# Channel-major input blocks of 512 tokens, with no transposes, in the input stage of a hybrid decoder block

**Profile.** One profiled execution on the slowest core, in us unless ns is written; L12 is line 12 of the kernel. 1 busy time (PEld: TensorE's weight loads), 2 busy tenths in 40 slices (PEclk: granted clock), 3 DMA queues, 4 the chain that ended last, 5 costly groups with the idle time before them and its releaser, 6 DMA issues.

```text
span 966.6 us, 16234 instructions; the slowest of 8 cores (965.6 to 966.6 us)
## 1 busy us (share of the span) xinstructions
PE 929.2 (96%) x5306; PEld 494.1 (51%) x5306; DVE 615.7 (64%) x860; ACT 357.0 (37%) x630; POOL 48.8 (5%) x67
## 2 busy tenths in 40 slices
PE   2899999999999999999999999999999999999997
PEld 1457867486776544444444444444444444444443
DVE  4796155678777534434477559965797569844587
ACT  4785167545677322222223331013200330023443
POOL 2211110102000000000000000000000000000000
PEclk9999999999999999999999999999999999999999
DMA  8973331411531980102097613131040405050034
GB/s 232 324 230 67 44 67 23 66 18 14 68 41 22 153 233 7 22 1 44 4 222 155 104 18 60 29 58 31 12 77 11 77 1 88 1 87 1 30 153 167
DMA packets 37823, 74.01 MB, mean 77 GB/s; under 512 B 22000, under 2 KB 22000, under 8 KB 35696
## 3 DMA queue, kind: packets, MB, share of 16 engines
q0 software_dynamic: 10368, 32.08, 22.3%
q1 hardware_dynamic: 27376, 40.90, 14.0%
HBM read 92.47 MB, written 8.39 MB: 104 GB/s over the span
## 4 chain that ended last, share of the span: by engine, by line
PE 91%; ACT 3%; DMA 2%; issue 2%; DVE 2%; SPq 0%; DVEq 0%; ACTq 0%; POOLq 0%
PE psf L475 51%; PE psf L735 15%; PE psf L519 8%; PE psf L523 6%; PE psf L530 3%; PE psf L601 1%; DMA arena<-w_in 1%; DMA arena<-xh 1%; PE psf L553 1%; PE psf L667 1%; ACT arena L817 1%; PE psf L595 1%; PE psf L615 1%; PE psf L633 1%; PE psf L650 1%
## 5 line engine op out<-in xcount | busy, mean ns | idle before, releaser
L475 PE MATMUL psf<-arena 128*128 128x512 bf16 x2304 | 498.4, 379 | 0.0
L475 PEld LDWEIGHTS psf<-arena 128*128 128x128 bf16 x2304 | 225.2, 98 | 270.9
L934 ACT ACTIVATE arena<-psf 128x512 f32<-128x512 f32 x128 | 76.4, 597 | 289.2 <-PE psf L475 272.0
L1122 DVE SCALAR_TENSOR_TENSOR arena<-psf,arena 128x512 f32<-128x512 f32 x200 | 144.9, 748 | 22.9 <-PE psf L475 10.5
L1131 DVE SCALAR_TENSOR_TENSOR arena<-psf,arena 128x512 bf16<-128x512 f32 x128 | 87.1, 690 | 96.5 <-ACT arena L934 96.5
L735 PE MATMUL psf<-arena 128*128 128x512 bf16 x672 | 145.5, 379 | 0.3
L519 PE MATMUL psf<-arena 128*128 128x512 bf16 (+1 forms) x480 | 113.6, 378 | 3.6 <-DMA arena<-w_in 3.0
L735 PEld LDWEIGHTS psf<-arena 128*128 128x128 bf16 x672 | 65.5, 98 | 80.3 <-issue 1.7
L1095 DVE TENSOR_TENSOR arena<-psf,arena 128x512 f32<-128x512 f32 x64 | 44.3, 692 | 96.6 <-PE psf L475 96.6
L923 ACT ACTIVATE arena<-psf 128x512 f32<-128x512 f32 x64 | 38.1, 597 | 118.4 <-PE psf L475 118.4
L894 ACT ACTIVATE arena<-arena 128x512 bf16<-128x512 f32 (+1 forms) x98 | 59.8, 618 | 29.6 <-DVE arena L1057 19.0
(11 more groups left out here) (84 smaller groups left out, 572.5 us busy)
## 6 DMA issues: line engine op xcount, KB each, us to landing
arena<-xh SPq DMA_DIRECT2D x48, 512.0 KB, 12.4
arena<-w_m POOLq DMA_DIRECT2D x16, 1024.0 KB, 11.2
arena<-w_in POOLq DMA_DIRECT2D x20, 512.0 KB, 9.9
y<-arena SPq DMA_DIRECT2D x15, 512.0 KB, 2.6
arena<-w_out POOLq DMA_DIRECT2D x1, 2048.0 KB, 18.2
arena<-btab SPq DMA_DIRECT2D x3, 512.0 KB, 4.2
arena<-w_po POOLq DMA_DIRECT2D x4, 384.0 KB, 6.3
arena<-gmix_b SPq DMA_DIRECT2D x1, 512.0 KB, 9.0
```

The costliest lines, as they stand in the source:

```text
L475: inst = pe.matmul(o, lhsT=l, rhs=r, start=i == 0, stop=i == len(pairs) - 1)
L934: act.activation(out=rtmp[no % 2], in_=w512(ps), func=AF.Relu).then_inc(relu_done, 1)
L1122: dve.scalar_tensor_tensor(out=hbuf[s][:, hs], in0=w512(full(dve, key)), scalar=r2[:, s:s + 1], in1=hbuf[s][:, hs], op0=ALU.mult, op1=ALU. ...
```

**Starting point.**

| what | before |
|---|---|
| median time of 3 runs | 968.53 us (968.51 to 969.0) |
| time of the profiled execution | 968.28 us |
| its span on the slowest core | 966.6 us |
| PE busy | 929.2 us (96%) |
| DVE busy | 615.7 us (64%) |
| ACT busy | 357.0 us (37%) |
| POOL busy | 48.8 us (5%) |
| DMA moved | 74.01 MB |

**Computes.**

```python
u = _rmsnorm(x, norm_mix_g)                       # x * rsqrt(mean(x*x) + 1e-6) * g, over 1024 channels
z = einsum('bsd,dn->bsn', u, w_in)                # q, k, v, pz, ga, gp
a = _attention_branch(q, k, v)                    # three head groups, (window, dilation) = (128,1), (512,4), (2048,16)
p = _pool_branch(pz, w_grp, scale)                # trailing means over 2, 4, 8, 16 tokens
merged = sigmoid(ga) * (a @ w_att_out) + sigmoid(gp) * (p @ w_pool_out)
h = x + merged @ w_out
h = h + square(relu(_rmsnorm(h, norm_mlp_g) @ w_mlp_in)) @ w_mlp_out
return _rmsnorm(h, norm_final_g)
```

**Patch.** The host hands the input over channel-major: eight blocks of 512 tokens (four own, four of the halo), each as 128 partitions by 8 x 512 numbers, so that partition p holds channels p, 128 + p, and so on. A block is loaded in four pieces of 128 x 1024 (two channel groups of 512 tokens), and the own tokens are handed over once more, token-major, for the later residual. The transposes and the copies out of them are gone. ScalarE writes the squares of a piece out in fp32. For block 0 TensorE adds them over the channels with eight fp32 matmuls against a matrix filled with 1/1024; for the other blocks GpSimd adds the four pieces (three additions), VectorE folds the two halves of the sum, and one fp32 matmul follows. The result stands in every partition of a PSUM bank. ScalarE turns it in place, by ln and exp over 128 x 512, into the inverse root, and VectorE writes `u` straight into `uT` or `uTh`, 512 columns at a time, as x * gain (one number per partition) * inverse root. The chains of a block run side by side: for each channel group one matmul of each chain, behind a semaphore for that piece of `u`. The next block's mean-square matmul stands after the sixth piece in the groups of blocks 1 and 2, and ahead of the first chains of the others.

```diff
+V_MAIN = v_pairs(2, 16, 32)
 LAST_IN = v_pairs(2, 0, 16) + [("kh", 1, 0, 3), ("kh", 1, 1, 3)] + v_pairs(1, 0, 4)
-def input_order():
-    out = [("tr", i) for i in range(4)]
-    for T in range(8):
-        chains = group_chains_in(T)
-        tiles = [("tr", 4 * T + 4 + s) for s in range(4)] if T < 7 else []
-        out += [chains[0]] + tiles[0:2] + [chains[1]] + tiles[2:3] + [chains[2]] + tiles[3:4] + [chains[3]]
-    return out + LAST_IN
-SQUARES = {0: ([4, 6], [8]), 1: ([10, 12], [14]), 6: ([], []), 7: ([], [])}
-for T in range(2, 6):
-    SQUARES[T] = ([4 * T + 8], [4 * T + 10])
-NORMS = {0: ([4, 5], [6], [7], []), 1: ([8, 9], [10, 11], [12], [13, 14])}
-for T in range(2, 7):
-    NORMS[T] = ([], [4 * T + 7], [4 * T + 8] if T < 6 else [], [4 * T + 9, 4 * T + 10] if T < 6 else [])
+def block_chains(b):
+    if b < 4:
+        return [(what, 2, c, b) for what in ("k", "q") for c in range(2)]
+    return [("kh", 2, c, b - 4) for c in range(2)]
+def input_steps():
+    out = [("ms", 0), (block_chains(0)[0:2], None), (block_chains(0)[2:4], None), ("ms", 1)]
+    out += [(block_chains(1), 2), (block_chains(2), 3), (block_chains(3), None)]
+    out += [V_MAIN[0], ("ms", 4), V_MAIN[1], V_MAIN[2]]
+    for b in (4, 5):
+        out += [(block_chains(b), None), V_MAIN[2 * b - 5], ("ms", b + 1), V_MAIN[2 * b - 4]]
+    out += [(block_chains(6), None), ("ms", 7), V_MAIN[7]]
+    return out + [(block_chains(7), None)] + LAST_IN
...
-        xs = [V(144 + 4 * i if i < 6 else 182 + 4 * (i - 6), 4 * KB) for i in range(NX)]
-        xn = [V(168 + 2 * i, 2 * KB, BF16) for i in range(NXN)]
-        gmix_b = V(176, 4 * KB)
-        junk_a = V(180, 2 * KB, BF16)
+        xs = [V(144 + 4 * i, 4 * KB) for i in range(NX)]
+        sq = [V(188 + 4 * i, 4 * KB) for i in range(4)]
+        sq_sum = V(204, 2 * KB)
...
+        def u_ready(e, b, kc=7):
+            if kc == 7:
+                emptied(e, [("ms", b)])
+            else:
+                e.wait_ge(u_done, 7 * b + kc + 1)
+        def x_slot_free(e, i):
+            u_ready(e, i // 4, 2 * (i % 4) + 1)
...
-            def turned(e_key, tiles, no, done):
-                pbv = claim(pe, e_key)[:, :].bitcast(BF16)
-                pe.wait_ge(done, no + 1)
+            def mean_squares(b):
+                ps = claim(pe, ("ms", b))
+                if b == 0:
+                    pe.wait_ge(mean_w_set, 1)
+                    for kc in range(8):
+                        if kc % 2 == 0:
+                            pe.wait_ge(squared, kc // 2 + 1)
+                        inst = pe.matmul(ps[:, :], lhsT=mean_w, rhs=sq[kc // 2][:, (kc % 2) * 512:(kc % 2 + 1) * 512],
+                                         start=kc == 0, stop=kc == 7)
+                else:
+                    pe.wait_ge(sq_folded, b)
+                    inst = pe.matmul(ps[:, :], lhsT=mean_w, rhs=sq_sum, start=True, stop=True)
+                inst.then_inc(ps_full[at["ms", b][0]], 1)
+            def group(keys, next_ms):
+                for key in keys:
+                    claim(pe, key)
+                    loaded(pe, W_OF[key[0]](key))
+                b = keys[0][3] + (4 if keys[0][0] == "kh" else 0)
                 for kc in range(8):
-                    inst = pe.transpose(pbv[:, kc * 128:(kc + 1) * 128], tiles[no % len(tiles)][:, kc * 128:(kc + 1) * 128], ident_b)
-                inst.then_inc(ps_full[at[e_key][0]], 1)
-            pe.wait_ge(ident_in, 16)
-            for n, key in enumerate(INPUT):
-                if key[0] == "tr":
-                    turned(key, xn, key[1], xn_done)
-                    continue
-                if key[0] in ("k", "kh") and key[1:3] == (2, 0):
-                    T = key[3] + (4 if key[0] == "kh" else 0)
-                    emptied(pe, [("tr", 4 * T + s) for s in range(4)])
-                elif key == ("v", 2, 0, 2):
-                    emptied(pe, [("tr", i) for i in range(16, 32)])
-                chain(key, 0, chain_shape(key)[0])
+                    u_ready(pe, b, kc)
+                    for kind, gi, c, T in keys:
+                        u = uTh if kind == "kh" else uT
+                        inst = pe.matmul(psf[at[kind, gi, c, T][0]][:, 0:512], lhsT=w_at[W_OF[kind]((kind, gi))][:, kc, c * 128:(c + 1) * 128],
+                                         rhs=u[:, kc, T * 512:(T + 1) * 512], start=kc == 0, stop=kc == 7)
+                        if kc == 7:
+                            inst.then_inc(ps_full[at[kind, gi, c, T][0]], 1)
+                    if kc == 5 and next_ms:
+                        mean_squares(next_ms)
...
-            def square(i):
+            def square(b, q):
+                i = 4 * b + q
                 act.wait_ge(x_in[i % NX], 16 * (i // NX + 1))
-                if i:
-                    act.wait_ge(squared, i)
-                act.activation(out=junk_a, in_=xs[i % NX], func=AF.Square, accum_out=ss[:, i:i + 1]).then_inc(squared, 1)
-            def one_over_root(i):
-                act.wait_ge(squared, i + 2)
-                act.activation(out=rs[:, i:i + 2], in_=ss[:, i:i + 2], func=AF.Ln, scale=1.0 / 1024.0, bias=eps_c).then_inc(logged, 1)
-                act.wait_ge(logged, i // 2 + 1)
-                act.activation(out=rstd[:, i:i + 2], in_=rs[:, i:i + 2], func=AF.Exp, scale=-0.5).then_inc(rstd_done, 1)
+                if b == 1 and q == 0:
+                    full(act, ("ms", 0))
+                elif b > 1 and q < 3:
+                    act.wait_ge(sq_added, 3 * (b - 2) + q + 1)
+                elif b > 1:
+                    act.wait_ge(sq_folded, b - 1)
+                act.activation(out=sq[q], in_=xs[i % NX], func=AF.Square).then_inc(squared, 1)
+            def one_over_root(b):
+                ps = full(act, ("ms", b))[:, :]
+                act.activation(out=ps, in_=ps, func=AF.Ln, bias=eps_c).then_inc(logged, 1)
+                act.wait_ge(logged, b + 1)
+                act.activation(out=ps, in_=ps, func=AF.Exp, scale=-0.5).then_inc(rstd_done, 1)
...
-            squares(0)
-            squares(2)
-            for T in range(8):
-                first, second = SQUARES[T]
-                chains = group_chains_in(T)
-                for i in first:
-                    squares(i)
-                out_of(chains[0:2])
-                for i in second:
-                    squares(i)
-                out_of(chains[2:4])
-            out_of(LAST_IN)
+            for q in range(4):
+                square(0, q)
+            one_over_root(0)
+            for q in range(4):
+                square(1, q)
+            out_of(block_chains(0))
+            square(2, 0)
+            square(2, 1)
+            one_over_root(1)
+            for b in (1, 2):
+                square(b + 1, 2)
+                square(b + 1, 3)
+                square(b + 2, 0)
+                square(b + 2, 1)
+                one_over_root(b + 1)
+                out_of(block_chains(b))
+            square(4, 2)
+            square(4, 3)
+            out_of(block_chains(3) + V_MAIN[0:1])
+            square(5, 0)
+            square(5, 1)
+            one_over_root(4)
+            for b in (4, 5):
+                square(b + 1, 2)
+                square(b + 1, 3)
+                out_of(V_MAIN[2 * b - 6:2 * b - 5])
+                square(b + 2, 0)
+                square(b + 2, 1)
+                out_of(block_chains(b))
+                one_over_root(b + 1)
+            square(7, 2)
+            square(7, 3)
+            out_of(V_MAIN[6:7] + block_chains(6))
+            one_over_root(7)
+            out_of(block_chains(7) + LAST_IN)
...
-            def normed(i):
-                dve.wait_ge(rstd_done, i // 2 + 1)
-                if i >= NXN:
-                    full(dve, ("tr", i - NXN))
-                dve.wait_ge(x_in[i % NX], 16 * (i // NX + 1))
-                dve.scalar_tensor_tensor(out=xn[i % NXN], in0=xs[i % NX], scalar=rstd[:, i:i + 1], in1=gmix_b,
-                                         op0=ALU.mult, op1=ALU.mult).then_inc(xn_done, 1)
-            def turned_out(i):
-                dst = uT[:, 0:8, i * 128:(i + 1) * 128] if i < 16 else uTh[:, 0:8, (i - 16) * 128:(i - 15) * 128]
-                key = ("tr", i)
-                ps = full(dve, key)
-                dve.tensor_copy(out=dst, in_=ps[:, :].bitcast(BF16)[:, 0:1024].rearrange("p (c t) -> p c t", c=8)
-                                ).then_inc(ps_done[at[key][0]], 1)
+            def normed(b):
+                u = uT[:, :, b * 512:(b + 1) * 512] if b < 4 else uTh[:, :, (b - 4) * 512:(b - 3) * 512]
+                R = psf[at["ms", b][0]]
+                dve.wait_ge(rstd_done, b + 1)
+                for kc in range(8):
+                    i = 4 * b + kc // 2
+                    if kc % 2 == 0:
+                        dve.wait_ge(x_in[i % NX], 16 * (i // NX + 1))
+                    inst = dve.scalar_tensor_tensor(out=u[:, kc, :], in0=xs[i % NX][:, (kc % 2) * 512:(kc % 2 + 1) * 512],
```

(164 more changed lines are left out.)

13 lines of the change are left out of this document (5 added, 8 removed).

**Effect.** Slower: a run takes 3.0% more time than it did.

| what | before | after |
|---|---|---|
| median time | 968.73 us (968.51 to 969.0, 4 runs) | 997.99 us (990.69 to 1005.31, 4 runs) |
| ratio | | 1.0302, interval 1.0201 to 1.0403 |
| span of core 3 in the profiled execution | 966.6 us | 983.8 us |
| DVE, ACT, POOL busy on the slowest core | 615.7, 357.0, 48.8 us | 614.6, 349.4, 97.6 us |

What follows compares the result with a forecast made beforehand. The prediction took each block's work, become one ring of about 10 us, to bound the input stage: block 3 done at 61 us, block 7 at 100.5, value chains at 123, 3 us later than before; hence 971.5 us, range 962 to 979.

Steps and rivals of the forecast that it cites:

- the ring: Input stage: pieces, fold, mean-square matmul, last chain pieces and key evictions in turn, 10 us a block against 8 to 9 of TensorE work.
- I allow 2 us once: Input stage: GpSimd's serial additions of squares, which no row prices, were allowed 2 us once in all.
- 10 us and some hand-offs, then 12: Input stage: a block's ring takes 10 us and some hand-offs; after 31 us the successors start normalising at 41 and 53.
- A second block that starts normalising near 31 us: Start of the reckoning in the input stage: the second block's normalising begins near 31 us, its successors' at 41 and 53.
- instead of 61: Input stage: the chains of block 3, the fourth block counted from 0, were to be done at 61 us.
- 9.7 was said: Input stage after block 3: some 9.7 us a block with value chains between, so block 7's chains done at 100.5 us.
- TensorE has 6 to 16 us less to do: Input stage: 20.3 us of transposes go, 15 fp32 matmuls of 4 to 14 us come, leaving TensorE 6 to 16 us less.
- the rival by which it keeps ten of them: Input stage: ring and value chains overlap well, TensorE keeps the ten microseconds spared, time 960 us; faster was given 0.31.
- 5.3 said: VectorE in the input stage: a block's eight normalised pieces of 512 columns take 5.3 us, near 0.65 to 0.69 us each.
- 1.2 said: ScalarE in the input stage: logarithm and exponential over 512 columns cost 1.2 us a block, by its 597 ns row.
- move the end one for one: After 119.98 us TensorE hardly waits, so what the input stage gains or loses moves the kernel's end one for one.
- The 22.7 us given for the last value chains: End of the input stage: the last value chains take 22.7 us after 100.5, ending at 123, 3 us later than before.

Runs made afterwards that it cites:

- one inverse root for all blocks: The changed kernel without the mean squares of blocks 1 to 7 and all that makes them, every block normalised with block 0's inverse roots: 963.69 us, ratio 0.9945.

**Why the prediction was wrong.**

The forecast was 971.5 us, within 962 to 979, with slower as the likeliest side; it is 997.99. The direction was right and the size was wrong by 26.5 us. Some 19.6 of them stand in the executions in which no core ran at a granted clock of 0.81 (990.69 and 991.55 us); the rest comes from the two executions with such cores.

**The main cause.** The mean square of the next block stands in a ring with the work of this one: while TensorE runs a block's chains, the next block's squares have to pass ScalarE, be added on GpSimd, folded on VectorE (the two halves of the sum added), summed over the channels by an fp32 matmul and turned into the inverse root by ScalarE, before VectorE can normalise that block in its eight pieces of 128x512. GpSimd's part of the ring is slow. With GpSimd's additions alone left out, and ScalarE's waits for them, the kernel took 979.1 us, and the median span of a core fell by 10 us, from 986.5 (cores without the stretch at 0.81) to 976.3; the kernel before had 966.6. With the mean squares of blocks 1 to 7 left out altogether, the kernel took 963.7 us, 5 less than before, and that span fell by 27. No run took the other 17 us apart link by link. In the stage on core 3 they are 15 us, and 10.6 of them lie between the first chain and the third block's first chain (28.2 us with the additions out, 17.6 with the mean squares out), where the second block waits for its mean square.

**"I allow 2 us once" for GpSimd's additions.** This is the step that failed most. They cost about 10. An addition took 2.36 us, three follow one another, the last two for the fourth block could start only at 51.11 us, when ScalarE had come to its squares, and a fold that takes 0.69 us by itself took 3.27 and 2.67 while GpSimd was adding. From the second block's first chain to the third's it was 13.0 us (36.05 to 49.06) and from there to the fourth's 16.3 (to 65.33), where 10 us and some hand-offs, then 12, had been reckoned.

**"A second block that starts normalising near 31 us."** It started at 35.15. The rows of the kernel after, core 3 (start us, duration, engine, line, count):

```profile
29.18 2.41 ACT L848 ACTIVATE arena<-psf 64x512 bf16<-64x512 f32 x4 [3.35 <-PE psf L588]
...
29.32 1.10 PE L575 MATMUL psf<-arena 128*128 128x512 f32 x2
31.62 2.00 ACT L863 ACTIVATE arena<-arena 128x1024 f32<-128x1024 f32 x2
33.65 0.66 ACT L868 ACTIVATE psf<-psf,arena 128x512 f32<-128x512 f32 x1
```

The block's mean square (L575) was there at 30.4, but ScalarE's list had four query evictions (L848) and two squares (L863) first, and ln (L868) began at 33.65. The fourth block's chains were done at 72.2 us instead of 61, so 11 of the 16 us of the miss up to the last value chains are made in the first four blocks; from there to the eighth block's end it was 11.0 us a block ((116.24 - 72.23) / 4) where 9.7 was said.

**"TensorE has 6 to 16 us less to do", and the rival by which it keeps ten of them.** It had about 1 us less to do. The 20.3 us of the transposes were busy time, in which the drawn-out end of each group counts. The timeline of the kernel before, TensorE (start us, duration):

```profile
33.67 3.62 PE L519 MATMUL psf<-arena 128*128 128x512 bf16 x16
...
81.16 0.61 PE L553 MATMUL psf<-arena 128*128 128x128 bf16 x8
81.60 1.92 PE L523 MATMUL psf<-arena 128*128 128x256 bf16 x16
```

And of the kernel after, core 3:

```profile
65.33 7.07 PE L588 MATMUL psf<-arena 128*128 128x512 bf16 x32 [0.91 <-DVE arena L1057]
...
72.23 1.91 PE L536 MATMUL psf<-arena 128*128 128x256 bf16 x16
...
73.98 1.02 PE L575 MATMUL psf<-arena 128*128 128x512 f32 x2
...
74.84 3.66 PE L536 MATMUL psf<-arena 128*128 128x256 bf16 x32
...
79.50 5.20 PE L588 MATMUL psf<-arena 128*128 128x512 bf16 x16 [1.01 <-DVE arena L1057]
...
84.54 1.91 PE L536 MATMUL psf<-arena 128*128 128x256 bf16 x16
```

At full clock eight transposes hold the engine for 0.44 us from start to the next start, not 0.61: 14.1 us for 32 tiles. An fp32 matmul of 512 columns, two records in the trace, holds it for 0.86 us (73.98 to 74.84), so 15 of them are 12.9 us. What the change takes off TensorE it gives back in another form. Before, from the second block's first chain (the second half of the row at 33.67, so from 35.4) to 99.06 us, where the last eight value chains begin, TensorE had 59 of 64 us filled with work: 160 chain matmuls of 0.216 us, eight value chains of 1.75, 24 groups of transposes of 0.44. After, from the second block's first chain at 36.05 us to the same value chains at 116.24, it had 53.7 of 80.2: the same chains and six fp32 matmuls.

Part of the time that it stood still has nothing to do with the mean square. In the four halo blocks, the last four, a normalised piece feeds two chains and not four, 0.43 us of matmuls for 0.67 us of normalising, so the sixteen matmuls of such a block take 5.0 us (79.50 to 84.54) and not 3.5. The kernels with the additions or the mean squares left out show the same 5.0 to 5.2.

**What held.** Normalising took 5.35 us a block (5.3 said), ln and exp 1.24 (1.2 said), and the ring did set the pace. What the stage loses does move the end one for one: behind the last value chains' start the kernels take 867.5 and 867.6 us. The 22.7 us given for the last value chains held one chain too many (1.75 us), which made the forecast later, so by luck the miss is that much smaller. Four blocks of 9.7 us from 61 come to 99.8, where 100.5 was written; that too is on the late side.

**What was not in the forecast at all.** In half of the executions of the changed kernel some cores worked at a granted clock of 0.81, in the profiled one from about 57 to 214 us, and ended some 15 us after the others; that is what lifts the median from 991 to 998. It appeared in 12 of 16 executions of the changed kernel and of the two variants that keep the additions and most of TensorE's waits (the fold made by a matmul, and one wait filled), and in none of 15 where the additions were out, where the mean squares were out, or where all of TensorE's waits were filled (seven of these 15 on another chip). Filling the one wait near 57 us did not remove it. Which part of the pattern brings it stays open.

**Clock.** After its waits TensorE worked at the lower of its two levels (granted 0.50, 1.2 GHz), near 20 to 23, 36 to 40 and 59 to 64 us. The Trainium skill, "TensorE: Matmul & The Clock Gate" (Part 1: The HAM clock gate), says that idling puts the array back to 1.2 GHz; the trace agrees. But with the waits filled, save for some half clock that was left, the time was 988.7 us, within 3 of the undisturbed changed kernel; and with the additions out, filling was worth 3 us of span. By the rows of the changed kernel the three stretches cost some 6 us at most, an estimate: 5.01 us for 16 matmuls that take 3.6 at full clock, 7.48 for 24 that take 5.34, and 5.5 for an fp32 matmul and eight others that take 2.8. So the clock is not the main cause.

**What to carry to other kernels.**

Taking work off the engine that is full pays only if nothing new has to come round to that engine in each step: before moving a sum onto slow engines, write down the ring from one block's first matmul to the next one's, with each engine's list in its order, and compare it with the work of a block. Price work on a pipelined engine by the distance of starts in the timeline, not by busy time. Leaving out a whole suspected path first shows how much there is to be had in all (here 27 us of a core's span, against 20 lost); leaving out one link then shows its part (here 10).

**What the runs showed of the hardware.**

VectorE's add of two SBUF tensors does not run beside GpSimd's: 0.68 or 0.69 us alone, 2.67 to 3.27 us when an addition of GpSimd was under way or began during it, and it ended some 0.6 us after that addition (the fold at 56.14 us ended at 58.81, the addition at 58.26). VectorE's normalising from SBUF and PSUM was not touched (5.34 to 5.36 us for eight pieces with and without GpSimd at work), while the same from two SBUF tensors was, in the kernel with one inverse root for all blocks: 6.86 us for five pieces beside a GpSimd multiplication of 5.65 us. The Trainium skill, "GPSIMD Engine Reference" (Specifications), names contention with VectorE's instructions of two SBUF inputs; the trace agrees in all three cases.

The stretch at 0.81, in the windows of the kernel after, core 1 (stretch, length, then busy time and count of PE, PEld, DVE, ACT and POOL, granted clock, DMA share, GB/s):

```profile
52.00:56.00 4.00, 4.00 (x20) 1.86 (x19) 3.81 (x6) 3.20 (x5) 2.46 (x2) 1.00 0.91 222
56.00:57.00 1.00, 0.77 (x4) 0.10 (x1) 0.00 (x0) 0.91 (x1) 1.00 (x1) 0.85 1.12 254
57.00:60.00 3.00, 0.00 (x0) 0.00 (x0) 1.59 (x1) 0.00 (x0) 3.00 (x2) 0.81 0.87 253
...
100.00:140.00 40.00, 37.91 (x217) 26.02 (x216) 19.29 (x27) 8.62 (x14) 18.23 (x10) 0.81 0.27 56
...
220.00:300.00 80.00, 79.20 (x606) 56.33 (x603) 63.71 (x93) 44.28 (x78) 6.26 (x9) 1.00 0.32 43
```

It begins while TensorE is busy (near 56.2 us here, in matmuls that run from 51.35 to 56.77) and comes on two neighbouring cores at once: 0 and 1 here, 2 and 3, 4 and 5 or 6 and 7 in other executions, with the two other cores of the die at 1.00 in the traces from 70 us on. The Trainium skill, "TensorE: Matmul & The Clock Gate" (Seeing it yourself), tells of a limiter that takes a whole die to 13/16 of the clock; the level is the same here, but in this stretch the traces show pairs of cores, with all eight at work, and that decides.
